# Four modulation steps of a two-layer decoder trunk multiplied at other places, and half tiles and parameters loaded by GpSimd

## The chip, the cores and the metric

The kernel runs on one core of a Trainium2 chip. The metric is the device time of one launch in microseconds (us). TensorE is called PE, its weight load PEld, VectorE DVE, ScalarE ACT, GpSimd POOL and SyncE SP; a queue in which an engine issues transfers has a q behind its name (SPq).

## The reference, cut to what matters

One inference step of a trunk of two layers, for a prompt of 256 tokens and 8 sequences of 8 tokens (320 columns in all), in float32. Each layer adds two feed-forwards (SwiGLU) around a mixer of four head groups:

```python
def ada_modulation(c, w, b):
    m = jax.nn.silu(c) @ w + b
    return jnp.split(m[:, None, :], N_MOD, axis=-1)      # N_MOD = 9

def modulate(h, shift, scale):
    return h * (1.0 + scale) + shift
# per layer, with shift1, scale1, gate1, shift2, ... = ada_modulation(c, w_ada[l], b_ada[l])
#   x += 1/2 * gate1 * SwiGLU1(modulate(RMSNorm(x), shift1, scale1))
#   u  = modulate(RMSNorm(x), shift2, scale2) @ w_in ; four mixers on the columns of u
#   x += gate2 * (per-head RMSNorm(concat(group outputs)) @ w_out)
#   x += 1/2 * gate3 * SwiGLU2(modulate(RMSNorm(x), shift3, scale3))
```

The nine vectors of a layer (shift, scale and gate of three sub-layers) come from `w_ada[l]`, 1024 x 9216, that is 4 MB for each vector. Eighteen products of `silu(c)` (9 rows) with 4 MB each run beside the rest. In the code they are the steps 0 to 17.

## The kernel before, in words

Activations lie transposed, the feature on the partitions and the 320 tokens in the columns: `xT` is the residual stream, `hT` the modulated norm.

**The ring.** All large weights go through one ring of five 1 MB slots in SBUF. `tl` is the list of its tiles in the order of use, made by `place_tile`, `place_ada` and `place_ffn`; SP walks the list (L579 to L582) and, before tile n, waits until tile n - 5 has been used: `sp.wait_ge(tl[n - RING][3], tl[n - RING][4])`. So a tile that is put into the list also delays what stands behind it by a slot.

**Modulation steps.** A step is four ring tiles ("ada tiles", 2 x 128 rows of `w_ada`, 1 MB) whose products (`ada`, L698) gather in one PSUM bank; ACT copies the sum to `rows` (`ada_copy`, L1320), PE turns it (`ada_turn`, L721), DVE adds the bias into `mod` (`ada_add`, L1618). Before, step 0 goes through the ring at the start; the steps 1 to 4 (scale and gate of the first sub-layer, shift and scale of the second, in layer 0) go in 32 half tiles of 0.5 MB through the two buffers of `aring` (the name in the profile is `sqk`), issued by SP between its ring tiles (`HALVES`, L584 to L587), eight before the first feed-forward and the others one behind each of its 128-column blocks j. The remaining steps are placed in the input projection (`WIN_ADA`, 20 tiles in layer 0 and 8 in layer 1) and at the mixer's end (`TAIL`, 16 and 8 tiles).

**Feed-forwards.** There are four, W = 0 to 3. A weight tile w is split into a high part and a low part: ACT rounds it (`high`, L1288) into one of four buffers, DVE subtracts (`low`, L1575) into the ring slot, and PE multiplies high by high, high by low and low by high (L764, L765, L766). The input pass runs over j = 0 to 21, on the tile pairs t = j // 2; the output pass over `mp` = 0 to 3 with three tiles each and two output blocks s, after which DVE adds the block to `xT` (`residual`, L1597 to L1601).

**Normalisation.** ACT squares the eight blocks of `xT` (`square`, L1297), PE sums each (`sum_squares`, L688), ACT takes the root (L1301), DVE the reciprocal (L1567), then DVE and ACT modulate (L1582 to L1592, L1309, L1314). Each engine does its instructions in the order in which they are written. At the output projection of a layer (L1262, eight blocks m over four ring tiles), PE does the sum of squares m - 1 behind block m. ACT does there `square(k)` for k = 0 to 7, and `high` of a next feed-forward's tile behind k = 1, 3 and 5; DVE does `residual(m)`, and `low` of the same tile behind m = 1, 3 and 5. At the end of the second feed-forward of layer 0 (W = 1), ACT takes the first three input tiles of W = 2 between its last tiles (tile 0 ahead of `square` 4 and 5, tiles 1 and 2 ahead of `square` 6 and 7) and the fourth behind `square` 7, ahead of the root; DVE subtracts tile 0 ahead of `residual(4)`, tile 1 ahead of `residual(6)`, tiles 2 and 3 behind `residual(7)`, ahead of the reciprocal.

**Parameters.** `load_params` is 35 small transfers for each layer: layer 0 issued by ACT behind the silu of c, layer 1 by POOL.

Of the kernel before, what the change touches and what calls it, by code (L numbers as in the profile page):

```python
# [58 lines left out]
for _name, _n in (("norm_ffn1", 8), ("norm_mix", 8), ("norm_ffn2", 8), ("ssd_conv_w", 24), ("ssd_conv_b", 6),  # L59
# [26 lines left out]
FFN_STEPS = (1, 2, 3, 4)  # L86

WIN_ADA = ({t: [(5 + t // 2, 2 * (t % 2)), (5 + t // 2, 2 * (t % 2) + 1)] for t in range(10)},
           {t: [(14 + t // 4, t % 4)] for t in range(8)})

WIN_STEP = ({1: 5, 3: 6, 5: 7, 7: 8, 9: 9}, {3: 14, 7: 15})

TAIL = ([(s, q) for s in range(10, 14) for q in range(4)], [(s, q) for s in range(16, 18) for q in range(4)])
# [14 lines left out]
def trunk(nc, A, O):  # L108
# [3 lines left out]
    with ctx:  # L112
# [368 lines left out]
        def place_ffn(W):  # L481

            l, win, wout = W // 2, ("w_ffn1_in", "w_ffn2_in")[W % 2], ("w_ffn1_out", "w_ffn2_out")[W % 2]
            for t in range(KF // 2):
                for part in range(2):
                    place_tile(("ffn", W, 2 * t + part), A[win][l].rearrange("(k p) n -> p k n", p=P)[
                        :, :, part * DFF + t * 256:part * DFF + t * 256 + 256], 8, 256, gu_done, W * KF + 2 * t + 2)
            if W == 0:
                for h in range(8 * len(FFN_STEPS)):
                    used["half", h] = len(used) + 1  # L490
# [6 lines left out]
        for q in range(4):  # L497
            place_ada(0, q)
        for l in range(depth):
            place_ffn(2 * l)  # L500
            for t, (c0, n) in enumerate(WIN):
                through = max(i for i, ch in enumerate(WCH) if ch[2] == t) + 1
                place_tile(("win", l, t), A["w_in"][l].rearrange("(k p) n -> p k n", p=P)[:, :, c0:c0 + n],
                           8, n, win_done, l * len(WCH) + through)
                for step, q in WIN_ADA[l].get(t, ()):
                    place_ada(step, q)
# [17 lines left out]
        def taken(i):  # L524
# [7 lines left out]
        BANK_FREE = {2: 1, 3: 2, 4: 3, 6: 6, 7: 7, 8: 8, 9: 9, 12: 11, 13: 12, 15: 15}  # L532
        ADA_DONE = [max(n for key, n in used.items() if key[0] == step or key[0] == "half" and step in FFN_STEPS
                        and key[1] // 8 == FFN_STEPS.index(step)) for step in range(len(STEPS))]

        HALVES = {pos["ada", 0, 3]: (0, 1), pos["ffn", 0, 0]: (2, 3), pos["ffn", 0, 1]: (4, 5, 6, 7), pos["ffn", 0, 3]: (8, 9)}
        HALVES |= {pos["ffn", 0, i]: (i + 4, i + 5) for i in range(6, 27, 2)}
# [1784 lines left out]
```

## Time and profile before

| | us |
|---|---|
| median of 3 runs | 2008.23 |
| lowest, highest | 2001.43, 2008.45 |
| the profiled execution | 2006.56 |
| its span in the trace | 2004.7 |

| engine | busy us | share of the span |
|---|---|---|
| PE | 1791.1 | 89% |
| PEld | 1520.4 | 76% |
| DVE | 978.6 | 49% |
| ACT | 585.5 | 29% |
| POOL | 206.3 | 10% |

The span is the time from the first to the last instruction of the trace; some 2 us lie around it. A row that says `[2.48 <-DMA ...]` gives the idle time of the engine just before that instruction, and what ended it. A granted clock of 0.50 is 1.2 GHz on PE, 1.00 is 2.4 GHz.

### The profile page before, as it was taken

What the parts mean: (1) busy time and instruction counts of PE and PEld (TensorE: products, weight loads), DVE (VectorE), ACT (ScalarE), POOL (GpSimd) and SP (SyncE); (2) the same over time, 40 slices, a digit from 0 to 9 for tenths busy, and PEclk for the clock granted to TensorE, in tenths of its full rate; (3) what the DMA queues carried; (4) which work ended last, traced back from release to release, by engine and by line L of the source; (5) the groups of instructions that cost most, each with busy time, mean ns of one, the idle gap of its engine ahead of it and who ended that gap; (6) DMA issues with size and microseconds to landing.
All of it is one profiled execution on the core that took longest, in us unless ns stands there. A gap on an engine that the chain in (4) does not pass through costs nothing.

```text
span 2004.7 us, 27629 instructions
## 1 busy us (share of the span) xinstructions
PE 1791.1 (89%) x11432; PEld 1520.4 (76%) x11432; DVE 978.6 (49%) x1755; ACT 585.5 (29%) x778; POOL 206.3 (10%) x373
## 2 busy tenths in 40 slices
PE   4888899999886899899997999989988688899998
PEld 2788888666664656799997999956766365589998
DVE  2443342356666673444435544235765756344443
ACT  2432331114221232433324433111423122244331
POOL 3000001520012400000000000062002140000000
PEclk8899999999866899899998999999986778989999
DMA  8545444867101156345442454484410115225442
GB/s 269 170 162 188 167 168 147 265 211 252 46 14 38 39 187 212 105 127 168 149 146 92 142 164 142 140 233 150 133 42 17 34 40 168 84 85 168 129 160 74
DMA packets 206089, 271.99 MB, mean 136 GB/s; under 512 B 11527, under 2 KB 182072, under 8 KB 205964
## 3 DMA queue, kind: packets, MB, share of 16 engines
q1 hardware_dynamic: 191760, 249.48, 37.7%
q0 software_dynamic: 13328, 20.65, 4.1%
q8 instruction: 90, 1.47, 0.3%
q14 instruction: 35, 0.29, 0.0%
q10 hardware_dynamic: 876, 0.09, 0.0%
HBM read 264.68 MB, written 5.50 MB: 135 GB/s over the span
## 4 chain that ended last, share of the span: by engine, by line
PE 77%; DVE 12%; DMA 6%; ACT 2%; issue 1%; ACTq 1%; SPq 1%; DVEq 0%
PE bank L764 14%; PE bank L766 14%; PE bank L765 14%; PE bank L873 10%; DMA sqk<-in_w_ada_dram 5%; PE bank L1262 4%; PE bank L1004 3%; PE bank L698 2%; PE bank L1159 2%; PE bank L997 1%; PE bank L1023 1%; PE bank L1171 1%; DVE big L2140 1%; PE bank L688 1%; DVE sq L2197 1%
## 5 line engine op out<-in xcount | busy, mean ns | idle before, releaser
L766 PE MATMUL bank<-hT_r,ring_r 128*128 128x320 f32 x1408 | 443.1, 315 | 0.0
L766 PEld LDWEIGHTS bank<-hT_r,ring_r 128*128 128x128 f32 x1408 | 269.8, 192 | 0.0
L764 PE MATMUL bank<-hT_r,lat_pages_r 128*128 128x320 f32 x704 | 220.9, 314 | 13.8 <-DVE gates_r L1592 13.6
L1575 DVE TENSOR_TENSOR ring_r<-ring,lat_pages_r 128x2048 fp32r<-128x2048 f32 (+1 forms) x68 | 151.5, 2230 | 149.5 <-ACT lat_pages_r L1288 149.5
L873 PE MATMUL bank<-hT,ring 128*128 128x320 f32 x736 | 214.4, 448 | 10.2 <-DVE hT L1588 10.2
L765 PE MATMUL bank<-gates_r,lat_pages_r 128*128 128x320 f32 x704 | 221.1, 314 | 0.0
L766 PE MATMUL bank<-big_r,ring_r 128*128 128x320 f32 x704 | 218.0, 310 | 0.0
L873 PEld LDWEIGHTS bank<-hT,ring 128*128 128x128 f32 x736 | 142.0, 196 | 73.4 <-issue 21.4
L1288 ACT ACTIVATE lat_pages_r<-ring 128x2048 fp32r<-128x2048 f32 (+1 forms) x68 | 126.5, 1862 | 128.0 <-PE bank L766 64.6
L764 PEld LDWEIGHTS bank<-hT_r,lat_pages_r 128*128 128x128 f32 x704 | 135.3, 192 | 19.6 <-issue 16.7
L765 PEld LDWEIGHTS bank<-gates_r,lat_pages_r 128*128 128x128 f32 x704 | 135.5, 192 | 0.0
L766 PEld LDWEIGHTS bank<-big_r,ring_r 128*128 128x128 f32 x704 | 132.0, 188 | 0.0
L1343 ACT ACTIVATE sq<-bank 128x320 f32<-128x320 f32 x88 | 38.1, 432 | 316.6 <-PE bank L766 316.6
L764 PE MATMUL bank<-hT_r,conv_r 128*128 128x320 f32 x352 | 113.5, 322 | 15.2 <-DVE gates_r L1592 15.0
L1575 DVE TENSOR_TENSOR ring_r<-ring,ext_r 128x2048 fp32r<-128x2048 f32 (+1 forms) x34 | 75.8, 2230 | 94.7 <-ACT ext_r L1288 94.7
L764 PE MATMUL bank<-big_r,lat_pages_r 128*128 128x320 f32 x352 | 109.8, 312 | 1.5 <-DVE wuq L1645 1.5
L765 PE MATMUL bank<-gates_r,conv_r 128*128 128x320 f32 x352 | 111.0, 315 | 0.0
L764 PE MATMUL bank<-hT_r,ext_r 128*128 128x320 f32 x352 | 108.6, 308 | 0.0
L765 PE MATMUL bank<-gates_r,ext_r 128*128 128x320 f32 x352 | 108.4, 308 | 0.0
L1575 DVE TENSOR_TENSOR ring_r<-ring,conv_r 128x2048 fp32r<-128x2048 f32 (+1 forms) x34 | 75.8, 2229 | 62.5 <-ACT conv_r L1288 62.5
L663 POOL DMA_DIRECT2D lat_pages<-in_cache_mla_latent_dram x128 | 69.0, 539 | 291.0 <-issue 291.0
L1288 ACT ACTIVATE ext_r<-ring 128x2048 fp32r<-128x2048 f32 (+1 forms) x34 | 63.4, 1865 | 96.6 <-DMA ring<-in_w_ffn_in_dram 53.0
(522 smaller groups left out, 3228.9 us busy)
## 6 DMA issues: line engine op xcount, KB each, us to landing
ring<-in_w_ffn_in_dram SPq DMA_DIRECT2D x88, 1024.0 KB, 5.4
ring<-in_w_ada_dram SPq DMA_DIRECT2D x56, 1024.0 KB, 5.4
ring<-in_w_ffn_out_dram SPq DMA_DIRECT2D x32, 1024.0 KB, 5.2
ring<-in_w_in_dram SPq DMA_DIRECT2D x22, 1024.0 KB, 7.3
sqk<-in_w_ada_dram SPq DMA_DIRECT2D x32, 512.0 KB, 8.5
ring<-in_w_ffn_out_dram SPq DMA_DIRECT2D x16, 768.0 KB, 4.7
lat_pages<-in_cache_mla_latent_dram POOLq DMA_DIRECT2D x128, 64.0 KB, 2.2
ring<-in_w_out_dram SPq DMA_DIRECT2D x8, 1024.0 KB, 8.1
```

Of the source, the lines that this page charges most:

```text
L663: pool.dma_start(lat_pages[:, g % 2, i], A["cache_mla_latent"][l, page]).then_inc(pages_loaded[g % 2], 16)
L698: ins = mm(bk[32 * g:32 * g + 32, 0:256], csT[:, k * NQ:k * NQ + 32], w[:, g * 256:(g + 1) * 256], start=k == 0, stop=k == KD - 1)
L764: mm(out, w_h, x_h, start=start, stop=False)
L765: mm(out, w_h, x_l, start=False, stop=False)
L766: return mm(out, w_l, x_h, start=False, stop=stop)
L873: ins = mm(bank[i % 3][:, 0:T], lhs, hT[:, k], start=k == 0, stop=k == KD - 1)
L1004: ins = mm(bank[4 + n % 2][:, (i % 2) * 256:(i % 2) * 256 + 256], latT[:, i], wukv[:, 0], start=True, stop=True)
L1159: ins = mm(bank[bk][64 * hh:64 * hh + 64, :], kv_tok[0:L, cc, j * P + hh * 64:j * P + hh * 64 + 64], rhs, start=True, stop=True)
L1262: ins = mm(bank[(m + 2) % 4][:, 0:T], w[:, k, (m % 2) * P:(m % 2 + 1) * P], hT[:, k], start=k == 0, stop=k == KD - 1)
L1288: o.go(f(w_hi_r[g % HI][:, 0:nk], slot(n, nk, 256), ACT.Copy), w_high)
L1343: o.go(f(sil[:, j % 2], bank[2 * (j % 2)][:, 0:T], ACT.Silu), silu_done)
L1575: go(v.tensor_tensor(slot_r(n, nk, 256), slot(n, nk, 256), w_hi_r[g % HI][:, 0:nk].bitcast(F32), ALU.subtract), w_low)
```

## The change

- Step 1 goes through the ring at the start, behind step 0. The three loads of x stand behind the first four ring tiles, and PE multiplies step 0 ahead of turning x. PE multiplies two tiles of step 1 ahead of the sums of squares, two behind them.
- The half tiles are left for the steps 2 to 4 (24 of them), and are issued by POOL, each behind a wait for its buffer; the first feed-forward uses one behind each block j, as before, and two in its output pass.
- Both parameter sets are issued by POOL, ahead of everything else; layer 1's are turned inside the first feed-forward.
- Five steps (`NORM_STEP`: 5, 12, 13, 14, 17) are placed at the other five normalisations: two ada tiles ahead of the first tile of the feed-forwards W = 1, 2 and 3 in the ring's list, the other two between their input tiles; three ada tiles ahead of the first `w_in` tile of each layer, the fourth behind the second. On PE they stand between the last sum of squares and the first product of the modulated norm, the later ones behind j = 5 and j = 9. The input projection keeps 16 of 20 tiles in layer 0 counting these (13 in the projection, 3 ahead) and 4 of 8 in layer 1 (1 and 3); the mixer's end keeps 12 of 16 in layer 0 and 8 of 8 in layer 1.
- The orders of `high`, `square`, `low` and `residual` at the output projection and at the end of a feed-forward are not changed.

The diff, cut to its core:

```diff
+HALF_STEPS = (2, 3, 4)
+NORM_STEP = {1: 5, 2: 12, 3: 13, 4: 14, 5: 17}
+WIN_ADA = ({1: [(5, 3)]} | {t: [(5 + t // 2, 2 * (t % 2)), (5 + t // 2, 2 * (t % 2) + 1)] for t in range(2, 8)},
+           {1: [(14, 3)]})
+TAIL = ([(s, q) for s in range(9, 12) for q in range(4)], [(s, q) for s in range(15, 17) for q in range(4)])
...
         def place_ffn(W):
 
+            step = NORM_STEP.get(3 * (W // 2) + 2 * (W % 2))
+            if step is not None:
+                place_ada(step, 0)
+                place_ada(step, 1)
...
+                if step is not None and t in (3, 5):
+                    place_ada(step, 2 + t // 5)
...
-        for q in range(4):
-            place_ada(0, q)
+        for q in range(8):
+            place_ada(q // 4, q % 4)
         for l in range(depth):
             place_ffn(2 * l)
+            for q in range(3):
+                place_ada(NORM_STEP[3 * l + 1], q)
...
-                sp.dma_start(rows_in[0], A["x_prompt"][0, 0:P, :]).then_inc(x_loaded, 16)
...
                 for n, (src, chunks, width, sem_free, count) in enumerate(tl):
+                    if n == 4:
+                        sp.dma_start(rows_in[0], A["x_prompt"][0, 0:P, :]).then_inc(x_loaded, 16)
...
                     sp.dma_start(slot(n, chunks, width), src).then_inc(slot_loaded[n % RING], 16)
-                    for h in HALVES.get(n, ()):
-                        if h >= 2:
-                            sp.wait_ge(ada_used, used["half", h - 2])
-                        v = STEPS[FFN_STEPS[h // 8]][1]
-                        sp.dma_start(aring[:, h % 2], A["w_ada"][0, (h % 8) * P:(h % 8 + 1) * P, v * D:(v + 1) * D]).then_inc(half_loaded[h % 2], 16)
...
+                load_params(pool, 0)
+                load_params(pool, 1)
...
+                        for h in range(8 * len(HALF_STEPS)):
+                            if h >= 2:
+                                pool.wait_ge(ada_used, used["half", h - 2])
...
                         after = {0: 3 * l + 1, 1: 3 * l + 3 if l + 1 < depth else None}[W % 2]
+                        norm_step = NORM_STEP.get(3 * l + 2 * (W % 2))
+                        if norm_step is not None:
+                            ada(norm_step, 0)
+                            ada(norm_step, 1)
...
+                                elif j in (5, 9):
+                                    ada(norm_step, 2 + j // 9)
...
-                load_params(ac, 0)
                 ac.wait_ge(x_copied, 6)
                 for k in range(KD):
                     square(0, k)
+                ada_copy(0)
                 norm_root(0)
-                ada_copy(0)
+                ada_copy(1)
                 high(0)
+                modulate(0)
                 high(1)
-                ada_copy(1)
-                modulate(0)
```

What this moves is seen in the order of the instructions. SP's queue at layer 0's output projection and the feed-forward W = 1 behind it, before (`w_out` are the projection's four tiles, `wo_done` counts its finished blocks m, `ada_used` the ada tiles used):

```order
L582 DMA ring<-in_w_ada_dram 128x2x1024 [waits ada_used] x2
L582 DMA ring<-in_w_ada_dram 128x2x1024 [waits win_done] x2
L582 DMA ring<-in_w_ada_dram 128x2x1024 [waits ada_used] x11
L582 DMA ring<-in_w_out_dram 128x8x256 [waits ada_used] x4
L582 DMA ring<-in_w_ffn2_in_dram 128x8x256 [waits ada_used]
L582 DMA ring<-in_w_ffn2_in_dram 128x8x256 [waits wo_done] x4
```

and now:

```order
L594 DMA ring<-in_w_ada_dram 128x2x1024 [waits ada_used] x7
L594 DMA ring<-in_w_out_dram 128x8x256 [waits ada_used] x4
L594 DMA ring<-in_w_ada_dram 128x2x1024 [waits ada_used]
L594 DMA ring<-in_w_ada_dram 128x2x1024 [waits wo_done]
L594 DMA ring<-in_w_ffn2_in_dram 128x8x256 [waits wo_done] x3
L594 DMA ring<-in_w_ffn2_in_dram 128x8x256 [waits ada_used] x2
```

The first feed-forward tile waited for the last ada tile of the mixer's end and now waits for the second `w_out` tile to be used; the second and third waited for the first and second `w_out` tile and now wait for the third and fourth.

SP's queue at the end of W = 1 and the start of W = 2, before (`fo_tile` and `fo_done` count the used tiles of the output pass):

```order
L582 DMA ring<-in_w_ffn2_out_dram 128x8x256 [waits fo_tile]
L582 DMA ring<-in_w_ffn2_out_dram 128x8x256 [waits fo_done]
L582 DMA ring<-in_w_ffn2_out_dram 128x6x256 [waits fo_tile]
L582 DMA ring<-in_w_ffn1_in_dram 128x8x256 [waits fo_tile]
L582 DMA ring<-in_w_ffn1_in_dram 128x8x256 [waits fo_done]
L582 DMA ring<-in_w_ffn1_in_dram 128x8x256 [waits fo_tile] x2
L582 DMA ring<-in_w_ffn1_in_dram 128x8x256 [waits fo_done]
```

and now:

```order
L594 DMA ring<-in_w_ffn2_out_dram 128x8x256 [waits fo_tile]
L594 DMA ring<-in_w_ffn2_out_dram 128x8x256 [waits fo_done]
L594 DMA ring<-in_w_ffn2_out_dram 128x6x256 [waits fo_tile]
L594 DMA ring<-in_w_ada_dram 128x2x1024 [waits fo_tile]
L594 DMA ring<-in_w_ada_dram 128x2x1024 [waits fo_done]
L594 DMA ring<-in_w_ffn1_in_dram 128x8x256 [waits fo_tile] x2
L594 DMA ring<-in_w_ffn1_in_dram 128x8x256 [waits fo_done]
L594 DMA ring<-in_w_ffn1_in_dram 128x8x256 [waits ada_used] x2
```

Each of the first four tiles of W = 2 moved back by two slots: the third waits for the last block of W = 1, and the fourth for the use of the first ada tile, which PE does behind the last sum of squares.

PE at the start, before:

```order
L737 MATMUL bank2<-cst,big 128x64 [waits x_copied]
L737 MATMUL bank2<-cst,big 128x64 x3
L698 MATMUL bank4<-ring,csT 32x256 [waits slot_loaded0,c_copied]
...
L698 MATMUL bank4<-ring,csT 32x256 x7
L688 MATMUL bank6<-sq,cst 128x320 [waits squared] x8
L748 MATMUL bank3<-cst,big 128x72 [waits params_loaded0]
L749 MATMUL bank3<-cst,big 128x92
L748 MATMUL bank3<-cst,big 128x72 [waits params_loaded1]
L749 MATMUL bank3<-cst,big 128x92
L698 MATMUL bank5<-sqk,csT 32x256 [waits half_loaded0]
```

and now:

```order
L754 MATMUL bank2<-cst,big 128x64 [waits x_copied]
L754 MATMUL bank2<-cst,big 128x64 x3
L712 MATMUL bank5<-ring,csT 32x256 [waits slot_loaded4]
L712 MATMUL bank5<-ring,csT 32x256 x7
L712 MATMUL bank5<-ring,csT 32x256 [waits slot_loaded0]
L712 MATMUL bank5<-ring,csT 32x256 x7
L702 MATMUL bank6<-sq,cst 128x320 [waits squared] x8
L763 MATMUL bank3<-cst,big 128x72 [waits params_loaded0]
L764 MATMUL bank3<-cst,big 128x92
L735 MATMUL bank4<-cst,rows 128x128 [waits ada_copied]
L735 MATMUL bank4<-cst,rows 128x128
L712 MATMUL bank5<-ring,csT 32x256 [waits slot_loaded1]
```

Step 0 (bank 4) moved ahead of the turning of x, and step 1 (bank 5) is fed from the ring instead of the two half buffers; PE no longer waits there for layer 1's parameters.

## Rows read from the trace of the kernel before

**Rows 1.** Windows of two feed-forwards: busy us (instructions) by engine, PEclk, DMA share, GB/s

```profile
57.94:346.58 288.64, 264.87 (x1806) 247.69 (x1806) 107.13 (x147) 88.91 (x102) 1.21 (x2) 0.97 0.48 159
1070.00:1308.00 238.00, 235.67 (x1594) 233.47 (x1593) 97.21 (x131) 79.04 (x90) 1.39 (x2) 1.00 0.45 141
```

**Rows 2.** Waits of PE in 57.9:346: line, waited for, us in total, times, longest

```profile
PE bank L698 <- DMA sqk<-in_w_ada_dram: 21.6, 10, 3.1
```

**Rows 3.** Windows of 1 us, PE alone: busy (x), granted clock, DMA share, GB/s

```profile
106.00:107.00 1.00, 1.00 (x5) 0.50 0.00 0
...
109.00:110.00 1.00, 1.00 (x8) 0.88 0.00 0
```

**Rows 4.** Timeline of the start: start us, us, engine, line, instruction, [idle before <-releaser]

```profile
11.05 4.72 PE L737 MATMUL bank<-cst,big 128*128 128x128 f32 x24 [4.01 <-DMA big<-in_x_sample_dram]
17.28 0.59 PEld L698 LDWEIGHTS bank<-ring,csT 128*32 128x32 f32 x16 [0.53 <-DMA ring<-in_w_ada_dram]
17.33 2.01 POOL L545 DMA_DIRECT2D big<-in_ssd_d_dram  x4
23.59 0.20 PEld L698 LDWEIGHTS bank<-ring,csT 128*32 128x32 f32 x8 [2.30 <-DMA ring<-in_w_ada_dram]
25.46 5.48 PE L688 MATMUL bank<-sq,cst 128*128 128x320 f32 x16
52.26 0.38 ACT L1320 ACTIVATE rows<-bank 128x256 f32<-128x256 f32 x1 [8.88 <-PE bank L698]
54.19 0.82 DVE L1582 TENSOR_TENSOR gates<-xT,zs 128x640 f32<-128x640 f32 x1
64.54 0.31 PE L764 MATMUL bank<-hT_r,ext_r 128*128 128x320 f32 x1
```

**Rows 5.** Half tiles: SP's queue, PE, landing; then POOL's 512 KB loads, KB each, median landing

```profile
115.00 1.69 SPq L587 DMA_DIRECT2D sqk<-in_w_ada_dram  x2
123.57 0.64 PE L698 MATMUL bank<-sqk,csT 128*32 128x256 f32 x8 [1.84 <-DMA sqk<-in_w_ada_dram]
DMA to landing us min/median/max: 8.2/8.7/10.0
ssd_state<-in_state_ssd_dram POOLq DMA_DIRECT2D x4, 512.0 KB, 6.1
```

**Rows 6.** Timeline of layer 0's output projection, and the landing of ring tiles there

```profile
779.93 4.47 PE L1262 MATMUL bank<-hT,ring 128*128 128x320 f32 x16
785.80 1.89 ACT L1288 ACTIVATE lat_pages_r<-ring 128x2048 fp32r<-128x2048 f32 x1
787.79 2.29 DVE L1575 TENSOR_TENSOR ring_r<-ring,lat_pages_r 128x2048 fp32r<-128x2048 f32 x1 [2.41 <-ACT lat_pages_r L1288]
790.00 0.48 DVE L1597 SCALAR_TENSOR_TENSOR xT<-bank,mod,xT 128x256 f32<-128x256 f32 x1
790.91 0.47 ACT L1297 ACTIVATE sq<-xT 128x320 f32<-128x320 f32 x1 [3.21 <-DVE xT L1601]
DMA to landing us min/median/max: 5.0/5.1/5.1
```

**Rows 7.** Timeline between the layers: SP's queue, ACT, PE

```profile
1026.74 27.21 SPq L582 DMA_DIRECT2D ring<-in_w_ffn_in_dram  x5
1047.22 1.92 ACT L1288 ACTIVATE lat_pages_r<-ring 128x2048 fp32r<-128x2048 f32 x1 [5.12 <-PE bank L766]
1054.94 1.89 ACT L1288 ACTIVATE lat_pages_r<-ring 128x2048 fp32r<-128x2048 f32 x1
1065.04 0.60 PE L764 MATMUL bank<-hT_r,conv_r 128*128 128x320 f32 x1 [9.15 <-DVE gates_r L1592]
```

**Rows 8.** Chain of waits in the input projections: start us, us, what

```profile
364.36 1.86 PE bank L698 x32
```

**Rows 9.** Timeline of PE before layer 0's output projection

```profile
754.17 4.48 PE L698 MATMUL bank<-ring,csT 128*32 128x256 f32 x48
763.95 6.23 PE L1262 MATMUL bank<-hT,ring 128*128 128x320 f32 x16 [2.48 <-DMA ring<-in_w_out_dram]
```

More of the change, by code:

```diff
@@ L505, in trunk @@
                 for step, q in WIN_ADA[l].get(t, ()):
-                    place_ada(step, q)
+                    if t > 1:
+                        place_ada(step, q)
             for step, q in TAIL[l]:
@@ L527, in taken @@
             return (win_act, at(win_act, by_act)) if WCH[i][0] in BY_ACT else (win_dve, at(win_dve, i + 1 - by_act))
[L532 to L537, printed above, removed]
+        BANK_FREE = {2: 1, 3: 2, 4: 3, 6: 6, 7: 7, 8: 8, 11: 10}
+        ADA_DONE = [max(n for key, n in used.items() if key[0] == step or key[0] == "half" and step in HALF_STEPS
+                        and key[1] // 8 == HALF_STEPS.index(step)) for step in range(len(STEPS))]
         N_PARAM, N_STATES, N_PROJ, N_STORE, N_STORE_ROWS = 35, 11, 7, 16, 4
@@ L729, in _ @@
                 ins.then_inc(c_turned, 1)
+                pe.wait_ge(c_copied, 1)
+                for q in range(4):
+                    ada(0, q)
                 pe.wait_ge(x_loaded, 48)
@@ L848, in _ @@
                     ffn(2 * l)
+                    for q in range(3):
+                        ada(NORM_STEP[3 * l + 1], q)
                     def win(i):
@@ L1352, in ffn @@
                             ada_copy(1 + j // 8)
+                        if W and j == 12:
+                            ada_copy(NORM_STEP[3 * l + 2 * (W % 2)])
                     act_part(KF - 1)
@@ L1575, in low, with layer_rows, normed @@
                     go(v.tensor_tensor(slot_r(n, nk, 256), slot(n, nk, 256), w_hi_r[g % HI][:, 0:nk].bitcast(F32), ALU.subtract), w_low)
-                def normed(i):
+                def layer_rows(l, rows_turned):
+                    ve.wait_ge(par_turned, l + 1)
+                    go(v.tensor_copy(bada[:, l], rows_turned[:, 0:72]))
+                    do(v.tensor_copy(par[:, l], rows_turned[:, 72:72 + NROW]))
+                def normed(i, first=None):
                     dst = hT if i == 1 else h_low
                     for k in range(0, KD + 2, 2):
+                        if k == 2 and first is not None:
+                            low(first)
                         if k < KD:
@@ L1654, in ffn @@
                             ada_add(1 + j // 8)
+                        if W == 0 and j == 6:
+                            layer_rows(1, bank[7][:, 208:280 + NROW])
+                        if W and j == 14:
+                            ada_add(NORM_STEP[3 * l + 2 * (W % 2)])
                     act_part(KF - 1)
```

68 lines of the change are left out of this document (35 added, 33 removed), and 3 rows, old and new, of the table STEPS.

## The prediction, made before the changed kernel was run

> **What bounds the kernel now.** First the engine shares of the table above: PE is busy 89% of the span, and no other engine over half, so a change counts where PE waits, where it does less, or where its clock moves. Then two windows that hold one feed-forward each [rows 1]: the third has PE busy for 235.7 of 238.0 us at full clock, the first for 264.9 of 288.6 at 0.97. The first is the only one that multiplies half tiles, and the list of waits puts 21.6 us of its idle time on their loads, ten waits of up to 3.1 us [rows 2]. Looked at in windows of 1 us, the clock falls to 0.50 behind such a wait and stays there for some 4 us, and PE is busy all that time [rows 3]; I count four such stretches, at 105, 194, 215 and 235 us. Last come the places where PE stands for a norm: the start [rows 4], the output projection [rows 6, 9] and the end of W = 1 [rows 7].
>
> **The start: 7.8 us gained.** Ring tiles 2 and 4 land at 17.28 and 23.59 [rows 4], so a 1 MB tile streams in 3.15 us, and x (1.25 MB) in 3.9. Without x ahead of it the first tile lands at 17.3 - 3.15 - 3.9 = 10.2, the fourth at 19.7, x at 23.6, and the four tiles of step 1 at 26.8, 29.9, 33.1 and 36.2. PE turns x in 4.7 us, to 28.3, multiplies two tiles at 1.3 us each (twice the 0.64 us of a half tile [rows 5]), to 31.2, sums the squares in 5.5 us, to 36.7, and with some 0.7 us of turning and two more tiles is ready at 40.0. From ACT's copy of step 1 to the norm's first product on DVE it is now 52.26 to 54.19, 1.9 us, so the norm begins at 41.9. It lasts to about 62.55 now, 8.4 us, and now holds the subtraction of tile 0 besides (2.29 [rows 6]): 52.5. Rounding tile 1 (1.9) and subtracting it (2.3) come behind it, so the second matrix begins at 56.7 and not at 64.54 [rows 4]. I take 7.8, from 12 (tile 1 hidden) to 3. Both parameter sets now go ahead on POOL, which issues four in 2.01 us [rows 4]: layer 0's 35 are out by 19 us and those of layer 1 by 37, and PE wants the first set at 36.7.
>
> **The first feed-forward: 29.6 us gained.** Now SP issues half tiles behind its ring waits, two at 115.00, and PE waits for the first until 123.57; they take 8.7 us with ring tiles ahead of them [rows 5]. POOL has nothing else in its way and issues each when its buffer is free, two blocks before it is needed. With two thirds of the 238 us of the third feed-forward in its input pass of 22 blocks [rows 1], a block is 7.2 us, and two are 14.4. POOL's own 512 KB loads land in 6.1 [rows 5], and even the longest landing of now, 10.0, would do. So the 21.6 us of waiting go, and so does the low clock that follows it: four stretches at half clock for 4 us each cost 2 us each, 8.0. Together 29.6, from 22 to 30.
>
> A rule of the Trainium skill speaks against this edit: "DMA: Bandwidth & Descriptors", section "SWDGE vs HWDGE vs iDMA", gives plain loads to SP or ACT, since what GpSimd issues is written by its own program into rings in SBUF, a path that VectorE can lock. Taken at its word it would make the half tiles late again, which is the third rival below. The trace speaks for the edit: 6.1 us against 8.7 [rows 5]. Its section "Queues, rings and completion order" gives a reason: a DMA engine takes turns between queues, so a half tile on a queue of its own need not stand behind two ring tiles. No row here shows that alone.
>
> **Input projections: 12.5 us gained.** Thirteen of twenty ada tiles stay inside layer 0's and one of eight inside layer 1's, so seven leave each (three of each now stand in the norm's gap). Each has cost 0.93 us on the chain (two in 1.86 [rows 8]): 6.5, and 6.0 since one of layer 1's lies beside DVE work. From 8 to 14.
>
> **The mixer's end of layer 0: 5.0 us gained.** PE does three ada tiles in 4.48 us just ahead of the output norm, then waits 2.48 for `w_out` [rows 9]. Four of sixteen tiles leave: I take two of the three, 3.0, and with `w_out` further ahead in the list most of the wait, 2.0. From 2 to 5.
>
> **What the norm steps cost PE.** Two tiles ahead of the first product and two inside W = 1, 2 and 3, at 0.93, would be 11.2. The first two fall into PE's wait for the norm (9.15 us at 1065.04 [rows 7]) and cost nothing while that stands; with no such gap they would cost 5.6. The two inside each, with three turnings of bank rows and layer 1's parameters at about 0.2 each, are 5.6 + 0.9 = 6.5. The same work in the gaps of `w_in` is free. I take +6.5, from 0 (PE's clock better kept) to 12.
>
> **The output projections: 71 us lost.** Here the ring's order matters. Two ada tiles stand ahead of the first feed-forward tile, so tile 0 waits for block m = 3, tile 1 for m = 5, tile 2 for m = 7, as the order above shows. But ACT's `square(2)` stands behind `high` of tile 0, and DVE's `residual(2)` behind its `low`; PE has the sum of square 2 behind block 3, ahead of block 4. So PE stands while the tile is fetched that it has itself just released. The wait is the landing, 5.1, copy to subtraction, 787.79 - 785.80 = 2.0, subtraction to residual, 2.2, residual to square, 0.9, and the square, 0.5 [rows 6]: 10.7 us. It is the same with tile 1 and `sum_squares(4)`. With tile 2 behind block 7, the residual and the square of that block had to be waited for anyway, so the landing, copy and subtraction (9.3) count and one residual more (0.5): 9.8. Together 31.2. A block at low clock takes 6.23 us against 4.47 [rows 9, 6], 1.8, with the sums 2.2, and I charge two of them: 35.6 for each layer, **71.2**. Low end 56, if PE does its block's second half meanwhile or ACT's copy overlaps the landing; high end 80 with a third block slow.
>
> **The end of W = 1: 19 us lost.** SP now issues the five first tiles of W = 2 as slots come free, at 1026.7, 1033.2, 1040.2, 1047.2 and 1053.6 (27.21 us of issuing and waiting [rows 7]). Tile 0 takes the third of these: landed 1045.3, copied 1047.2, subtracted 1049.4; `square` 4 and 5 come that late, and the last block ends some 4.0 later, at 1057.6. Tile 2 is issued only then, lands at 1062.7, is copied by 1064.6, the squares 6 and 7 follow to 1065.5 and the sums to 1066.4. Then comes the first ada tile, to 1067.7, which frees the slot of tile 3: it lands at 1072.8, is copied at 1074.7 and subtracted at 1077.0, and ahead of the root and of the reciprocal. Now this tile is copied at 1056.8 and subtracted at 1059.1, and PE's first product is at 1065.0, 5.9 later. 1077.0 + 5.9 = 1082.9, 18.0 later than now, and about 1 for the clock: +19, from 14 to 23.
>
> **The sum.** Gains 7.8 + 29.6 + 12.5 + 5.0 = 54.9. Costs 6.5 + 71.2 + 19.0 = 96.7. The difference, 41.8, on the profiled execution's 2006.6 is 2048.4; the median lies 1.7 above that execution, which the range takes in. **2049 us**, 2.0% slower than the median.
>
> **Rivals.** *The waits of the ring are short* (the other side). If PE were not held by the squares at the output projections, or the tiles had landed in time, the 71 would go and the kernel would take 1978, faster. The sign turns when six waits of 10.5 us come to less than 29 us in all, or under 5 us each. For it speaks only that nothing in the trace shows these waits yet; against it, that the landing alone is 5.1 and that copy, subtraction and square stand in one order on three engines. 0.06.
>
> *The clock is kept.* With ada tiles in the norms' gaps PE rests less, and the products behind would not start at half clock. Five gaps at about 2 us are 10: 2039. The trace shows both levels behind waits [rows 3], but not how little rest is enough, 0.2.
>
> *Half tiles late on POOL.* If POOL's issue or its descriptors are as late as SP's, the 29.6 are lost: 2078. The 6.1 us speak against it. 0.05.
>
> *The start doesn't gain.* x comes 12 us later than now, and if parameters, squares or copies wait behind it, the 7.8 are gone: 2056. 0.14.
>
> *The change does not do what it says*: the steps at the norms could be placed and still be multiplied late, so that the modulated norm waits for them. The order shows each turned by j = 13, and its users are a sub-layer later; 0.02, and then slower still.
>
> **How the numbers follow.** The forecast, with its terms within their bounds, has 0.53. The bounds of the two large costs (56 to 80, 14 to 23) and of the gains would add up to 2014 and 2074 if all erred together; taken as independent they are some 15 us each way. So the range is 2034 to 2062, which takes in the kept clock and the lost start and leaves out the fast rival, the late half tiles and the tails. About 0.5% (10 us) is what a measurement of this kernel can tell from no change: faster than 1998 has 0.07, within it 0.03 (half of the stalls hidden), slower than 2018 has 0.90.
>
> **What would show it.** Right: in the first feed-forward no wait for `sqk` is left, and its window is near 259 us; the second matrix of j = 0 begins near 57. At each output projection PE's block m = 4 and m = 6 come with some 10 us idle, released by ACT's square, and the tile's issue on SP's queue stands right behind block 3 and 5; between the layers PE's first product comes some 25 us behind the last block of W = 1 and ACT's copy of tile 3 is released by a DMA. Wrong: waits under 5 us at those blocks, or squares that run ahead of the copies; then the sum of costs is wrong and the kernel is near its old time or faster. If half tiles are still waited for, the gain of the first feed-forward is what failed.

## The result, and the profile after

The changed kernel takes 2058.64 us in the median of 4 runs (2052.44 to 2061.45), the kernel before 2007.22 in these runs: a ratio of 1.026, 95% interval 1.024 to 1.027. The profiled execution is the lowest of the four, 2052.44, with a span of 2050.4 us, 45.7 more than before; the sum of the prediction gives 2048.4 for it. The head of the page of the changed kernel (busy us, share of the span and count of instructions by engine):

```profile
span 2050.4 us, 27626 instructions
PE 1793.4 (87%) x11432; PEld 1519.2 (74%) x11432; DVE 977.8 (48%) x1757; ACT 587.1 (29%) x778; POOL 236.3 (12%) x432
```

PE's busy time is nearly what it was (1791.1): 43 of the 46 us that the kernel lost are waiting. Where they went is seen by cutting both traces at the same instructions of PE: the first product of each feed-forward, of each input projection and of each output projection. The mixer's end is cut at the last long wait of the mixers (line 1032 before, at 659.2 and 1605.2 us; line 1056 now, at 614.3 and 1614.5).

| stretch | before | after | difference | forecast |
|---|---|---|---|---|
| to the first product of W = 0 | 57.97 | 53.93 | -4.0 | -7.8 |
| W = 0 and the norm behind it | 294.7 | 264.5 | -30.2 | -29.6 |
| projections and mixers, both layers | 598.1 | 579.7 | -18.4 | -12.5 |
| mixers' ends, both layers | 208.5 | 201.0 | -7.5 | -5.0 |
| output projection of layer 0, to W = 1's first product | 48.8 | 87.1 | +38.3 | +35.6 |
| output projection of layer 1, to W = 3's first product | 49.2 | 86.6 | +37.4 | +35.6 |
| W = 1 and the norm of W = 2 | 252.3 | 277.3 | +25.1 | +19 and 2.2 |
| W = 2, and W = 3 with the end | 495.1 | 500.3 | +5.2 | +4.3 |
| sum, before rounding | 2004.7 | 2050.4 | +45.7 | +41.8 |

The list of waits of PE names the new bound. The three longest of the whole changed kernel (line, waited for, us in total, times, longest):

```profile
PE bank L702 <- ACT sq L1321: 79.1, 10, 10.9
PE bank L775 <- DVE gates_r L1625: 21.9, 8, 14.0
PE bank L775 <- DVE ring_r L1600: 16.0, 1, 16.0
```

The first, a sum of squares that waits for ACT's square, was not among the long waits before. The waits for half tiles (33.4 us in the whole kernel, 21.6 of it in [rows 2]) are gone: inside the first feed-forward no wait of PE for `sqk` is left. In what follows `lat_pages_r`, `conv_r` and `ext_r` are the buffers that ACT rounds a weight tile into, and `ring_r` is the tile that DVE has subtracted in its slot. The chain of waits in layer 0's output projection shows what one such wait is made of (start us, us, what):

```profile
733.76 1.90 PE bank L1286 x7
735.68 5.12 DMA ring<-in_w_ffn_in_dram
740.88 1.92 ACT lat_pages_r L1312
742.89 2.29 DVE ring_r L1600
...
746.52 1.44 PE bank L702 x2
747.96 5.60 PE bank L1286 x16
...
758.43 5.00 DMA ring<-in_w_ffn_in_dram
763.51 1.92 ACT lat_pages_r L1312
765.52 2.29 DVE ring_r L1600
...
769.15 1.44 PE bank L702 x2
```

Block 3 ends at 735.7, and with it the slot that SP waits for comes free; the next tile is fetched (5.12), rounded by ACT (1.92) and subtracted by DVE (2.29), and only then come the residual, the square and PE's sum at 746.5. The links have the durations that [rows 6] gave; what is new is that PE waits for the whole chain. The three waits are on PE's timeline, each with its idle time in brackets:

```profile
746.52 1.44 PE L702 MATMUL bank<-sq,cst 128*128 128x320 f32 x2 [10.87 <-ACT sq L1321]
769.15 1.44 PE L702 MATMUL bank<-sq,cst 128*128 128x320 f32 x2 [10.75 <-ACT sq L1321]
792.50 2.50 PE L702 MATMUL bank<-sq,cst 128*128 128x320 f32 x4 [10.84 <-ACT sq L1321]
```

and between the layers, where [rows 7] had the first product at 1065.04:

```profile
1042.72 2.50 PE L702 MATMUL bank<-sq,cst 128*128 128x320 f32 x4 [4.54 <-ACT sq L1321]
1059.28 2.50 PE L702 MATMUL bank<-sq,cst 128*128 128x320 f32 x4 [7.74 <-ACT sq L1321]
1078.98 0.60 PE L775 MATMUL bank<-hT_r,conv_r 128*128 128x320 f32 x1 [14.01 <-DVE gates_r L1625]
```

ACT's timeline there shows what stood ahead of the squares and of the root: the copies of the tiles 2 and 3, each waited for from memory.

```profile
1056.95 1.91 ACT L1312 ACTIVATE lat_pages_r<-ring 128x2048 fp32r<-128x2048 f32 x1 [11.57 <-DMA ring<-in_w_ffn_in_dram]
1058.77 0.81 ACT L1321 ACTIVATE sq<-xT 128x320 f32<-128x320 f32 x2
1068.87 1.91 ACT L1312 ACTIVATE lat_pages_r<-ring 128x2048 fp32r<-128x2048 f32 x1 [9.29 <-DMA ring<-in_w_ffn_in_dram]
```

### The profile page after: what moved, and what is told of

It is laid out like the page before. It is cut to its first block, busy times and chain, and to the rows that moved or that the text cites. A ratio compares the mean times of both kernels' runs of the same rounds, so it can differ in the third digit from the quotient of the medians.

```text
span 2050.4 us, 27626 instructions
## 1 busy us (share of the span) xinstructions
PE 1793.4 (87%) x11432; PEld 1519.2 (74%) x11432; DVE 977.8 (48%) x1757; ACT 587.1 (29%) x778; POOL 236.3 (12%) x432
## 4 chain that ended last, share of the span: by engine, by line
PE 78%; DVE 14%; DMA 4%; ACT 3%; issue 1%; SPq 0%; DVEq 0%; ACTq 0%
PE bank L775 15%; PE bank L777 15%; PE bank L776 15%; PE bank L897 9%; PE bank L1286 4%; DMA ring<-in_w_ffn_in_dram 3%; PE bank L1028 2%; PE bank L712 2%; PE bank L702 2%; PE bank L1183 2%; PE bank L1021 1%; DVE ring_r L1600 1%; DVE big L2174 1%; DMA ring<-in_w_ada_dram 1%; PE bank L1195 1%; PE bank L1047 1%
## 5 line engine op out<-in xcount | busy, mean ns | idle before, releaser
L897 PE MATMUL bank<-hT,ring 128*128 128x320 f32 x736 | 209.9, 442 | 4.5 <-DVE hT L1621 4.3
L897 PEld LDWEIGHTS bank<-hT,ring 128*128 128x128 f32 x736 | 140.6, 194 | 65.7 <-issue 10.8
L775 PE MATMUL bank<-hT_r,conv_r 128*128 128x320 f32 x352 | 112.8, 320 | 30.2 <-DVE ring_r L1600 16.0
L702 PE MATMUL bank<-sq,cst 128*128 128x320 f32 x96 | 38.8, 526 | 79.1 <-ACT sq L1321 79.1
```

The costliest lines, as they stand in the source:

```text
L702: ins = mm(bank[6][:, 0:T], c("ones"), sqx[:, k], start=k == 0, stop=k == KD - 1)
L775: mm(out, w_h, x_h, start=start, stop=False)
L897: ins = mm(bank[i % 3][:, 0:T], lhs, hT[:, k], start=k == 0, stop=k == KD - 1)
```

## The experiments

Two theories were to be told apart. **Theory 1:** the loss is the program order. ACT's squares and DVE's residuals stand behind a tile whose slot PE has only just freed, because two ada tiles stand ahead of it in the ring. **Theory 2:** the loss is the steps at the norms themselves, by their work on PE or by their transfers.

### The order of the copies undone

`order_out` leaves the ring alone and moves the copies at the output projections, on ACT and in the same way on DVE:

```diff
-                        if k in (1, 3, 5):
-                            high((2 * l + 1) * FT + k // 2)
+                        if k in (4, 6):
+                            high((2 * l + 1) * FT + k // 2 - 2)
                     norm_root(3 * l + 2)
                     modulate(2)
+                    high((2 * l + 1) * FT + 2)
```

> The changed kernel with one thing altered: at both output projections the rounding (ACT) and subtraction (DVE) of the next feed-forward's tiles 0 and 1 stand behind square and residual 4 and 6 instead of 1 and 3, and those of tile 2 behind the modulated norm instead of behind 5. The ring's order, the transfers and the modulation steps are as in the changed kernel. Theory 1 (program order: ACT's squares and DVE's residuals stand behind a tile whose slot PE has only just freed): the three waits of 10.8 us in each output projection go, the stage from its first block to W's first product falls from 87 us to about 50, and the kernel takes 2058.6 - 2 x 37 = about 1985. Theory 2 (the work and the transfers of the steps at the norms cost it, by PE work or by contention for the DMA engines): within 10 us of 2058.

Measured: 1983.07 us, 0.989 of before (0.986 to 0.991). Between the first block and W = 1's first product (717 to 768) the waits of PE are these, and the squares hold it for 1.6 us and not for 32.5:

```profile
PE bank L775 <- DVE gates_r L1626: 4.8, 1, 4.8
PE bank L1286 <- DVE hT L2239: 1.9, 1, 1.9
PE bank L702 <- ACT sq L1321: 1.6, 1, 1.6
```

The forecast from theory 1 holds to 2 us, and theory 2 is out for this part. `order_all` does the same at the end of W = 1:

```diff
-                            if g < 12 or W % 2 and l + 1 < depth and g < 15:
+                            if g < 12:
                                 high(W * FT + KF + g)
+                        if W % 2 and l + 1 < depth and mp == 3:
+                            high(W * FT + KF + 12)
+                            high(W * FT + KF + 13)
...
-                    if W % 2 and l + 1 < depth:
-                        high(W * FT + KF + 15)
...
                         norm_root(3 * l)
                         modulate(0)
+                        high(2 * l * FT + 2)
+                        high(2 * l * FT + 3)
```

> The kernel order_out, with the same done at the end of W = 1: the first tile of W = 2 is rounded and subtracted ahead of squares 6 and 7, the second is subtracted behind the last residual, and the third and fourth are rounded and subtracted behind the modulated norm, so that neither the last squares nor the root and the reciprocal wait for a tile. Theory 1: the stretch from W = 1's first product to W = 2's falls from 277 us to about 255 (252 before and two ada tiles inside), and the kernel takes about 1963. Theory 2: no difference from the changed kernel by more than 10 us.

Measured: 1957.38 us, ratio 0.977 (0.975 to 0.978). W = 2's first product now stands right behind the norm, with 5.0 us of idle time where there were 14.0, 252.8 us behind W = 1's (I had expected 255, and a time of 1963, 6 us more than came):

```profile
1019.15 0.61 PE L775 MATMUL bank<-hT_r,conv_r 128*128 128x320 f32 x1 [5.04 <-DVE gates_r L1628]
```

So the same change, with the copies in another order, is 2.4% faster than the kernel before instead of 2.6% slower. The two orders together were worth 101 us (2058.64 - 1957.38), 76 of them at the output projections.

### The place in the ring undone, and a smaller dose

`pos_late` takes the other half of the mechanism away; `pos_one` leaves one of the two ada tiles ahead (its inner ones stand behind the pairs 1, 3 and 5). PE multiplies the inner ones behind j = 1, 5, 9 and 13, or 1, 5 and 9. The steps in question are 12, 13 and 17.

```diff
-            if step is not None:
-                place_ada(step, 0)
-                place_ada(step, 1)
...
-                if step is not None and t in (3, 5):
-                    place_ada(step, 2 + t // 5)
+                if step is not None and t in (1, 3, 5, 7):
+                    place_ada(step, t // 2)
```

> The changed kernel with the other half of the mechanism undone: the orders on ACT and DVE stay, but the four ada tiles of the steps 5, 13 and 17's companions in W = 1, 2 and 3 all stand inside the feed-forward (behind the tile pairs 1, 3, 5 and 7, multiplied behind j = 1, 5, 9 and 13) and none ahead of its first tile. Nothing fills PE's gap at these three norms then. Theory 1: the same waits go as in order_all, and two ada tiles more in each of three feed-forwards cost 6 x 0.93 = 5.6 us: about 1968. Theory 2 (amount of work and transfers, not their place): as many tiles as now, so within 10 us of 2058. If the filled gap keeps PE's clock up, order_all is faster than this kernel by more than 5.6 us.

> A smaller dose: one ada tile ahead of the first tile of W = 1, 2 and 3 and three inside, the orders on ACT and DVE as in the changed kernel. Each next tile then has one block more of lead (4.85 us a block, 9.7 us for two) against a chain of 10.8 us. Theory 1: a wait of some 1 us in place of each of the six of 10.8, the fourth tile of W = 2 subtracted some 4 us later than in the kernel before, so about 1975. A theory in which every ada tile placed ahead costs the same would put it half way between the changed kernel and pos_late, near 2013.

Measured: 1968.63 us (ratio 0.981, 0.980 to 0.983) and 1970.40 (0.982, 0.980 to 0.984). Either half of the mechanism, taken away alone, ends the loss, and with one tile ahead most of it is gone too: the price is no sum over tiles, which would have given 2013. It is the time by which the chain is longer than the lead, and with one tile ahead the lead is two blocks (9.7 us) against a chain of 10.8. In `pos_one` the sums of squares of layer 0's output projection wait as follows:

```profile
742.98 0.81 PE L701 MATMUL bank<-sq,cst 128*128 128x320 f32 x2 [2.20 <-ACT sq L1319]
...
763.57 1.71 PE L701 MATMUL bank<-sq,cst 128*128 128x320 f32 x4 [0.94 <-ACT sq L1319]
```

3.1 us in all against 32.5. The list of the chain shows why the three waits of some 1 us came as 2.2, none and 0.9:

```profile
731.13 6.13 DMA ring<-in_w_ffn_in_dram
752.97 4.87 DMA ring<-in_w_ffn_in_dram
```

Tile 0 landed in 6.1 us and not in 5.1 (why is open), so its chain took 11.9 us against 9.7 of lead. That wait put PE's next blocks off, so tile 1 had 12.0 us from the end of block 3 (740.8) to its sum (752.8) and cost nothing. Tile 2 had 9.7 again. At the end of W = 1 the kernel pays more, 260.5 us to W = 2's first product against 256.6 in `pos_late`.

`pos_late` is 11.2 us slower than `order_all`. The two ada tiles more inside three feed-forwards explain 5.6 by my estimate. By the test that I had set (more than 5.6) the filled gap would keep PE's clock, but the traces do not bear it out: W = 1 starts at half clock in both. Windows of 4 us from W = 1's first product (us, PE busy, granted clock), `order_all` and then `pos_late`:

```profile
766.38:770.38 4.00, 3.90 (x12) 0.50 0.50 161
```

```profile
768.59:772.59 4.00, 3.82 (x12) 0.54 0.00 0
```

In the profiled executions, 15.3 us apart, 4.9 of the difference lie in layer 1's projections and mixers, where no instruction differs but the clock does: 1.9 of them are the 48 small products of `wdt`, which take 4.66 us in `order_all` (granted clock 0.99) and 6.54 in `pos_late` (0.67). Why the clock fell there is open.

### Half of the order: which link holds PE

`low_late` is the changed kernel with DVE's subtractions at the output projections moved and ACT's rounding left where it was.

```diff
-                        if m in (1, 3, 5):
-                            low((2 * l + 1) * FT + m // 2)
+                        if m in (4, 6):
+                            low((2 * l + 1) * FT + m // 2 - 2)
```

> The changed kernel with only DVE's half of the order altered at the two output projections: the subtraction (low) stands behind residual 4, residual 6 and the modulated norm, while ACT's rounding (high) stays behind square 1, 3 and 5. It splits the wait of 10.8 us into its links. If ACT's copy ahead of the square is enough to hold PE, six waits remain, each made of the landing (5.2), the copy (1.9) and the square (0.5), 7.6 us: six times 3.2 less, about 2040. If only DVE's subtraction held PE, by way of the residual, the waits go and it takes about 1985, like order_out. If the ring's order costs in another way, it stays at 2058.

Measured: 2036.61 us (ratio 1.016, 1.013 to 1.019), 22 us less than the changed kernel. The three waits of layer 0's output projection (714 to 795):

```profile
PE bank L702 <- ACT sq L1321: 22.7, 3, 7.7
```

7.6 each, as landing, copy and square add up. Both engines' orders count: each tile's copy is on the chain by ACT, and its subtraction, with the residual behind it, adds 3.2 us by DVE.

### One part alone: the half tiles

`halves_only` is the kernel before with `HALVES` taken out of SP's loop, and this in POOL's stream:

```diff
+                        for h in range(8 * len(FFN_STEPS)):
+                            if h >= 2:
+                                pool.wait_ge(ada_used, used["half", h - 2])
+                            v = STEPS[FFN_STEPS[h // 8]][1]
+                            pool.dma_start(aring[:, h % 2], ...).then_inc(half_loaded[h % 2], 16)
```

> The kernel before with one part of the change alone: all 32 half tiles are issued by POOL, behind its own parameters, each after a wait for its buffer; nothing else is altered. Theory 1 (the half tiles were late because SP issued them between ring tiles): PE's waits for them inside the first feed-forward (21.6 us) go, and the drops of the clock with them (8.0), about 1976; the start, where eight half tiles must be loaded one pair after the other, gains 3 us at most. Rival (what POOL issues is late, or the load from memory is what takes the time): 2006 or slower.

Measured: 1981.32 us (ratio 0.988, 0.985 to 0.991), 23 us less than before; I had expected 29. The window of the first feed-forward with its norm is 266.4 us long, 28.3 less than before, with the clock at 0.98 and not at 0.96:

```profile
59.70:326.09 266.39, 259.41 (x1809) 242.58 (x1809) 110.96 (x152) 91.38 (x105) 18.92 (x32) 0.98 0.54 175
```

The start is 1.7 us later than before instead of 3 earlier: POOL's first half tiles stand behind its parameters, and PE waits for them there six times, up to 6.2 us. The landing inside the feed-forward (60 to 300 us), the answer to [rows 5], is the same in this kernel and in the changed one:

```profile
sqk<-in_w_ada_dram POOLq DMA_DIRECT2D x22, 512.0 KB, 5.7
```

### The start

`order_start` is `order_all` with tile 1 of W = 0 rounded and subtracted inside the norm:

```diff
                     for k in range(KD):
+                        if k == 2 and tile is not None:
+                            high(tile)
...
+                        if k == 4 and second is not None:
+                            low(second)
```

> order_all with the start altered too: tile 1 of the first feed-forward is rounded behind the first of the four parts of the modulation, and subtracted ahead of the third part, so that it no longer stands behind the whole norm. PE waits for both tiles of a pair ahead of the pair's first product. If tile 1's chain (rounded at 49.6, subtracted at 53.8) is what holds the first product at 53, PE starts when tile 1 is subtracted, near 48, then goes at the pace of the norm's last parts (done near 54), and the second matrix begins near 55 and not 58: about 4 us less, 1953.5. If the norm itself holds it, no difference from order_all (1957.4).

Measured: 1950.82 us, ratio 0.973 (0.970 to 0.975), the fastest of all. PE's timeline of the changed kernel, and behind it of this one:

```profile
53.93 0.60 PE L775 MATMUL bank<-hT_r,conv_r 128*128 128x320 f32 x1 [15.98 <-DVE ring_r L1600]
59.16 0.30 PE L775 MATMUL bank<-hT_r,ext_r 128*128 128x320 f32 x1
```

```profile
45.70 0.61 PE L775 MATMUL bank<-hT_r,conv_r 128*128 128x320 f32 x1 [9.25 <-DVE ring_r L1604]
53.27 0.40 PE L775 MATMUL bank<-hT_r,ext_r 128*128 128x320 f32 x1
```

The first product comes 8.2 us earlier than in the changed kernel and the second matrix 5.9. Against `order_all`, where they stand at 52.86 and 57.91, it is 7.2 and 4.6, where I had expected about 5 and 3. PE starts when tile 1 is subtracted (45.6) and goes at the norm's pace then, as expected.

### The parameters: from POOL or from ACT

Four kernels on one question: who issues the parameters. All four have the orders of `order_all`. `params_act` is `order_all` with this edit.

```diff
-                load_params(pool, 0)
                 load_params(pool, 1)
...
+                load_params(ac, 0)
                 ac.wait_ge(x_copied, 6)
```

> order_all with another part of the change undone: layer 0's 35 parameter transfers are issued by ACT behind the silu of c, as before, and not by POOL. If PE doesn't wait for them at the start (its turning of them stands behind the sums of squares, which end near 34.6) the time is that of order_all within 3 us, 1957. If ACT's queue of 35 issues delays its squares (they began at 27), it is slower by what they are late, up to 6 us.

Measured: 1964.70 us (ratio 0.980, 0.977 to 0.983), 7.3 slower than `order_all`: the second case of the two, but not for its reason. ACT's last issue is at 18.0, long before its squares; x itself lands late. PE's turning of x in `order_all` and in `params_act`:

```profile
20.43 4.72 PE L754 MATMUL bank<-cst,big 128*128 128x128 f32 x24 [3.29 <-DMA big<-in_x_sample_dram]
```

```profile
24.67 4.06 PE L753 MATMUL bank<-cst,big 128*128 128x128 f32 x24 [4.51 <-DMA big<-in_x_sample_dram]
```

Two causes were on the table: POOL's large loads come earlier when its queue is shorter (theory 3), or two queues of small transfers at once slow the ring's (theory 4).

```diff
                 load_params(pool, 1)
+                pool.wait_ge(ada_used, 6)
```

> params_act with one wait added: POOL, whose queue is 35 issues shorter there, waits until PE has used the second tile of step 1 (the sixth ada tile) before it issues the states, the first half tiles and the 879 KB of constants. Theory 3: params_act was 7.3 us slower than order_all because these 1.9 MB came 18 us earlier and took bandwidth from the ring tiles of step 1 and x (at 400 GB/s, 4.8 us of it), that is, layer 0's parameters on POOL served as a delay. Then the wait gives the time back: 1957 to 1959, with x landed near 21.5 and the sixth tile near 29. Rival (ACT's queue of 35 issues, or their packets, are what delays x and the squares): it stays at 1964.

Measured: 1965.23 us (ratio 0.979, 0.977 to 0.981), and x again at 24.68. Theory 3 falls as the cause of the late x. `params_serial` moves layer 1's set behind the first half tiles on POOL; `params_all_act` gives both sets to ACT.

> params_wait, with layer 1's 35 parameter transfers taken out of the way too: POOL issues them behind the first half tiles, so that up to PE's sixth ada tile only ACT's 35 small transfers run beside SP's queue. Theory 4: in params_act and params_wait two queues of small transfers at once, ACT's and POOL's, take turns with the ring's queue on the DMA engines, and each 1 MB tile streams in 3.0 us and not 2.6; with one such queue x lands near 21 as in order_all and the kernel takes about 1957. Rival (ACT's small transfers slow the ring's by themselves): x near 24.7 and 1964 again.

> Both layers' 70 parameter transfers issued by ACT, one after the other, nothing by POOL up to the sixth ada tile. Theory 4 (two small queues at once): one small queue again, x near 21; ACT issues until about 5 + 70 x 0.33 = 28 us and its squares come 1 to 2 us later than in order_all (27), so 1957 to 1960. Rival (ACT's small transfers slow the ring's by themselves): x at 24.7 or later, 1964 or above.

Measured: 1962.65 and 1961.53 us (ratios 0.979, 0.976 to 0.982, and 0.978, 0.976 to 0.981), with x at 20.35 and 20.60:

```profile
20.35 4.72 PE L754 MATMUL bank<-cst,big 128*128 128x128 f32 x24 [3.04 <-DMA big<-in_x_sample_dram]
```

So on x the forecasts of theory 4 came true: with one queue of small transfers beside SP's it lands 4 us earlier, whoever issues them. One rival stays: in the two slow cases twice as many small transfers are also issued in the same time (70 up to 19 us), and no run has so many on one queue. Against it speaks that up to 24 us the small queues moved 708 packets in `params_all_act`, 1149 in `order_all` and 1604 in `params_act`, with x at 20.6, 20.4 and 24.7: the first 440 more cost nothing there. On the time I was wrong, for other waits take the gain. In `params_serial` POOL's large loads now start at 29 us and not at 38, and ACT waits for W = 0's first tile; in `params_all_act` ACT issues until 31.5, and its squares hold PE. ACT's row in each:

```profile
41.72 1.91 ACT L1312 ACTIVATE conv_r<-ring 128x2048 fp32r<-128x2048 f32 x1 [5.96 <-DMA ring<-in_w_ffn_in_dram]
```

```profile
31.56 2.98 ACT L1320 ACTIVATE sq<-xT 128x320 f32<-128x320 f32 x8 [26.29 <-issue]
```

That first tile may be theory 3's effect in another place: both sets on POOL, one behind the other, keep its 1.9 MB away from the start's own loads. No run shows this alone.

## Why the prediction was right

**The direction and its cause.** Where and why the kernel loses was forecast as it came: the six waits at the output projections, each behind the copies of a tile that waits for the block just done. Two were forecast at 10.7 and measured at 10.87 and 10.75. The third measured 10.84, and 1.00 of it was there before (PE's wait for the last square, at 805.3), so it added 9.84 against 9.8. Layer 1's three are 10.68, 10.86 and 10.85. For the clock I charged two blocks of 2.2 us for each layer; the blocks behind the waits took 5.81 and 6.43 us against 4.47, and the sums twice their time. Together 38.3 and 37.4 against 35.6. The rival on the other side (short waits, 1978) did not come; `order_out` shows that another order of the copies is all that it lacked.

**The end of W = 1.** 25.1 against 21.2 (19, and 2.2 for two inner tiles and a turning). The links were the forecast ones. Moved by what W = 1 began earlier and had grown by, 8.9 us, tile 0 was to land at 1036.4 and was copied from 1037.15; the wait at `square` 4 and 5 was 4.54 us, and 4.0 forecast. The term that was too small is the clock. I charged 1 us; the granted clock was 0.74 from there to the end of the last block and 0.55 in the sums and ada tiles behind it. Tile 2 came 3 us later than forecast, and the first product 5.0 behind my chain (4.0 with the 1 us charged).

**The first feed-forward.** 30.2 against 29.6 (up to PE's last squares, the stretch of the forecast's 259 us, it is 258.8), and `halves_only` gives 28.3 of it to the queue alone. POOL's half tiles land in 5.7 us where SP's took 8.7 [rows 5]. The Trainium skill ("DMA: Bandwidth & Descriptors", section "SWDGE vs HWDGE vs iDMA") prefers SP or ACT for plain loads; this trace does not bear that out for loads that have a deadline of their own. It does not compare the two ways of issuing either, since SP's half tiles stood behind ring tiles in their queue and POOL's did not; that this is the reason is argued, not shown alone.

**The start.** Here a step failed. I let the first product begin at 52.5 and the second matrix at 56.7. But PE waits for both tiles of a pair ahead of the pair's first product (`wg, wu = tile(2 * t), tile(2 * t + 1)`), so it began behind tile 1's subtraction, at 53.9, and the second matrix at 59.2. The gain was 5.4 us on the second matrix, 4.0 on the first product, not 7.8. `order_start` shows it: with tile 1 subtracted earlier, PE starts at 45.7. It was luck that the miss was so small: the norm's first operation on DVE began at 39.1 and not at 41.9, chiefly since the first tiles came 2.6 to 2.9 us apart and not 3.15, and x with them at 21.8 and not at 23.6. From 39.1 my sum gives 53.9 for the second matrix, and it came 5.2 later, the time of the first matrix, most of it at half clock.

**Projections and mixers.** 18.4 against 12.5, by two terms. The ada tiles were well sized: PE's time for them falls from 19.3 to 12.7 us in layer 0 and from 8.6 to 1.1 in layer 1, 14.1 in all. The rest, 4.3, is nearly all layer 0's (3.9), and there it is the clock behind the filled gap of the norm, the rival of the kept clock: the first 48 products of layer 0's projection take 14.09 us, 0.29 each; before, the first 32 took 11.69, 0.37 each.

```profile
318.40 14.09 PE L897 MATMUL bank<-hT,ring 128*128 128x320 f32 x48 [2.17 <-DVE hT L1621]
```

```profile
352.68 11.69 PE L873 MATMUL bank<-hT,ring 128*128 128x320 f32 x32 [5.25 <-DVE hT L1588]
```

PE is idle for 2.2 us there and not for 5.3. But that alone does not keep the clock. Layer 1's projection has the same three ada tiles and the same idle time (2.17 us) ahead of it, and starts low. The first 4 us of each in the changed kernel (us, PE busy, granted clock, DMA share, GB/s):

```profile
318.40:322.40 4.00, 3.85 (x12) 1.00 1.05 301
1330.68:1334.68 4.00, 4.00 (x9) 0.57 1.07 310
```

W = 1, behind a norm with two ada tiles, starts low too (0.50 in `order_all`). What makes the difference is open. The mixers' ends gained 7.5 and not 5.0: 4.5 in layer 0, and 3.0 in layer 1, which I had left out and where the placing is the same; its clock was 0.82 against 0.80 in the mean.

**The norm steps' own work.** W = 2 and W = 3 lost 5.2 us together, 4.3 of it foreseen.

**The sum and the median.** The sum gives 2048.4 for an execution that took 2052.4, and it is closer than its terms: start, output projections, W = 1 and the norm steps came 13 us dearer than forecast, the other gains 9 us larger, and that these nearly cancel is luck. Much of what was missed on both sides is PE's clock. The four runs have their median 6.2 us above that execution, and I had given the median 1.7. The ends 2014 and 2074 are mis-added as well: with all bounds as stated (costs 70 to 103, norm steps 0 to 12, gains 61 to 35) they are 2016 and 2087; the range did not use them.

## What to carry to other kernels

A tile that is put ahead in a ring costs not its own bytes but the lead of all behind it. Count, for each load, the time from the release of its slot to the instruction that must not wait for it, and look at what stands behind its first reader in program order, on every engine. If the reader stands ahead of something that the releasing engine needs (here a square), a few slots less of lead turn a hidden load into a wait on the whole chain (here one tile ahead cost 3.1 us of waits at layer 0's output projection, two cost 32.5). Move the reader before you give up the placing.

## What the hardware showed that I had not expected

- **Two queues of small transfers beside a large one.** With 35 small transfers each on ACT and on POOL at once, the first ring tile was used by PE at 9.16 us and x at 24.67; with one such queue, by either engine, at 8.0 to 8.6 and 20.4 to 21.8 (one profiled execution of each kernel; the changed kernel and `order_start` have the late ends). Up to 24 us, 6.7 MB were moved in `params_act` against 7.3 in `order_all` (6.9 in the changed kernel). The transfers are tiny (0.09 MB for a whole set on ACT), so it is not their bytes. The Trainium skill ("DMA: Bandwidth & Descriptors", section "Queues, rings and completion order") says that a DMA engine takes turns between the queues that have work, a packet at a time; the runs fit that, and no run here shows the turns themselves.
- **PE's clock in a row of waits.** In `params_act` PE multiplies the fourth ada tile of the start in 1.93 us, in `order_all` in 1.07, with 1.0 and 1.5 us of idle time ahead: the two levels of the clock. A closer spacing of the loads is not what decides it. The changed kernel has the same start as `order_all`, and its first four tiles begin within 8.1 us, yet its fourth takes 1.94; in `params_serial` they begin within 8.2, and the fourth takes 1.07. What decides it is open.
